# The first half of the first weight tile loaded and split in two pieces, and nine unread products in place of eleven

### What is the reference?

```
h = x
u = rmsnorm(h, norm_g[0]);  h = h + dsa_mixer(u, a_w_in, a_w_out)
u = rmsnorm(h, norm_g[1]);  h = h + dilated_mixer(u, b_w_in, b_w_out)
return rmsnorm(h, final_g)

dsa_mixer: q, k, v, iq, ik, iw, z = split(u @ w_in)
  score = sum over heads of relu(iq . ik) * iw ; keep the 128 best keys of each query
  o = softmax(q . k over the kept keys) . v ;  return (o * silu(z)) @ w_out
```

### What was edited?

The first 128 columns of tile 0 (block 0, with the gains in them) are loaded by a DMA of their own, with a semaphore of its own; the other 384 columns of the half follow in a second DMA. ACT and DVE split the two pieces apart. DVE takes the second piece after `u_lo` of block 0. The counts that the engines wait for rise by one, since there is one piece more; TensorE waits for the first piece before block 0 and for the second before block 1. `WARM` falls from 11 to 9.

```
-WARM, WARM_BANK = 11, 7
+WARM, WARM_BANK = 9, 7
+        first_block_landed = sem("first_block_landed")
+        first, rest = slice(0, P), slice(P, D_MODEL // 2)
         def hi_count(g):
-            return g + 3
+            return g + 4
             if g < 3:
-                eng.wait_ge(early_lo_ready, 3 + g)
+                eng.wait_ge(early_lo_ready, 4 + g)
-            load_half(0, one, halves_landed[0])
+            load_half(0, first, first_block_landed)
+            load_half(0, rest, halves_landed[0])
             load_x(1)
             load_half(1, one, halves_landed[1])
...
-                high_step(G_IK, at, ALL, 1, 1)
+                high_step(G_IK, at, ALL, 1 + at, 1 + at)
-                high_step(G_IQ[0], at, CHOOSING, 2, 2)
+                high_step(G_IQ[0], at, CHOOSING, 3, 3)
-                high_step(G_IK, at, ALL, 1 + late, 1 + late)
-                high_step(G_IQ[0], at, CHOOSING, 2 + late, 2 + late)
+                high_step(G_IK, at, ALL, 2 + late, 2 + late)
+                high_step(G_IQ[0], at, CHOOSING, 3 + late, 3 + late)
...
-            split_half(0, one, halves_landed[0])
+            split_half(0, first, first_block_landed)
+            split_half(0, rest, halves_landed[0])
...
-            dve.wait_ge(halves_landed[0], 16)
+            dve.wait_ge(first_block_landed, 16)
             dve.tensor_copy(gain[:, :], w_raw[:, 0, G_AT:G_AT + 2 * KT]).then_inc(gain_ready, 1)
             dve.wait_ge(gain_ready, 1)
             dve.wait_ge(x_landed[0], 16)
             dve.tensor_scalar(u_hi[:, 0, :], h[:, 0, :], gain[:, 0:1], None, ALU.mult).then_inc(first_hi_ready, 1)
-            split_early(0, one, 1)
+            split_early(0, first, 1)
             dve.wait_ge(first_hi_ready, 1)
             u_part(0, 0)
+            split_early(0, rest, 2)
             first_u(1)
-            split_early(1, one, 2)
+            split_early(1, one, 3)
...
-            split_early(0, other, 3)
-            split_early(1, other, 4)
+            split_early(0, other, 4)
+            split_early(1, other, 5)
-            split_early(2, slice(0, D_MODEL), 5, third_raw)
+            split_early(2, slice(0, D_MODEL), 6, third_raw)
```

### What does the profiler show before the change?

How to read it: one execution, slowest core, us unless ns; L and a number is a source line. 1 busy time by engine, 2 the same in 40 slices (tenths; PEclk the granted TensorE clock), 3 DMA queues, 4 the chain that set the end, 5 groups by cost and what they waited for, 6 DMA issues and landing times.

```text
span 924.0 us, 13297 instructions
## 1 busy us (share of the span) xinstructions
PE 915.2 (99%) x4732; PEld 791.9 (86%) x4732; DVE 648.5 (70%) x1458; ACT 434.9 (47%) x806; POOL 551.4 (60%) x413
## 2 busy tenths in 40 slices
PE   9999999999999999999999999999999999999997
PEld 8898888888888888888888898989898888988886
DVE  7898898677767751147878786888878787875213
ACT  6665323455555643253543545353543545453335
POOL 2676544555555554457666776667666677674544
PEclk9999999999999999999999999999999999999999
DMA  9322332111111123222222212222222221222322
GB/s 331 122 103 78 115 110 94 46 46 48 68 46 46 50 88 114 92 91 69 92 93 92 91 58 80 93 85 76 69 92 92 92 73 72 84 92 69 136 69 92
DMA packets 24114, 82.00 MB, mean 89 GB/s; under 512 B 2672, under 2 KB 2928, under 8 KB 24048
## 3 DMA queue, kind: packets, MB, share of 16 engines
q1 hardware_dynamic: 23760, 80.62, 24.8%
q10 hardware_dynamic: 288, 0.52, 0.2%
HBM read 79.04 MB, written 2.10 MB: 88 GB/s over the span
## 4 chain that ended last, share of the span: by engine, by line
PE 88%; DVE 5%; POOL 2%; DMA 2%; ACT 1%; issue 1%; SPq 1%; ACTq 0%; DVEq 0%; POOLq 0%
PE ps L366 15%; PE ps L368 15%; PE ps L367 15%; PE ps L527 3%; PE ps L526 3%; PE ps L525 3%; PE ps L401 3%; PE ps L400 3%; PE ps L399 3%; PE ps L515 3%; PE ps L517 3%; PE ps L516 3%; PE ps L464 2%; PE ps L451 2%; PE ps L452 2%; PE ps L453 2%
## 5 line engine op out<-in xcount | busy, mean ns | idle before, releaser
L1487 POOL TENSOR_TENSOR w_lo<-w_raw,w_hi 128x1024 fp32r<-128x1024 f32 x136 | 328.9, 2424 | 173.1 <-ACT w_hi L731 172.5
L366 PE MATMUL ps<-u_hi,w_hi 128*128 128x512 f32 (+1 forms) x712 | 275.7, 387 | 0.4 <-POOL w_lo L1487 0.2
L368 PE MATMUL ps<-u_hi,w_lo 128*128 128x512 f32 (+1 forms) x712 | 274.8, 386 | 0.0
L367 PE MATMUL ps<-u_lo,w_hi 128*128 128x512 f32 (+1 forms) x712 | 274.5, 386 | 0.0
L366 PEld LDWEIGHTS ps<-u_hi,w_hi 128*128 128x128 f32 x712 | 133.7, 188 | 26.3 <-DVE u_lo L1088 0.6
L368 PEld LDWEIGHTS ps<-u_hi,w_lo 128*128 128x128 f32 x712 | 133.7, 188 | 25.8
L367 PEld LDWEIGHTS ps<-u_lo,w_hi 128*128 128x128 f32 x712 | 133.8, 188 | 25.4
L731 ACT ACTIVATE w_hi<-w_raw 128x1024 fp32r<-128x1024 f32 x136 | 141.6, 1053 | 28.5 <-DMA w_raw<-weights 18.6
L1267 DVE STREAM_TRANSPOSE bias_a<-neg_s 32x320 f32<-32x320 f32 x240 | 120.7, 503 | 25.2 <-POOL neg_s L1534 22.1
L1544 POOL TENSOR_TENSOR pT_both<-bias_a,pT_both 128x896 fp32r<-128x896 f32 (+1 forms) x30 | 46.6, 1574 | 70.5 <-ACT pT_both L859 70.5
L839 ACT ACTIVATE probs<-neg_s,neg_max 128x128 f32<-128x128 f32 (+3 forms) x128 | 70.5, 552 | 33.5 <-DVE neg_max L1249 33.5
(11 more groups left out here) (231 smaller groups left out, 1750.1 us busy)
## 6 DMA issues: line engine op xcount, KB each, us to landing
w_raw<-weights SPq DMA_DIRECT2D x136, 512.0 KB, 3.2
gated<-x_rows SPq DMA_DIRECT2D x4, 512.0 KB, 8.4
h<-x_turned SPq DMA_DIRECT2D x7, 256.0 KB, 6.1
out<-gated SPq DMA_DIRECT2D x6, 256.0 KB, 2.0
w_raw<-weights SPq DMA_DIRECT2D x4, 256.0 KB, 5.1
table<-rope_tables SPq DMA_DIRECT2D x2, 512.0 KB, 7.6
neg_s<-weights SPq DMA_DIRECT2D x1, 512.0 KB, 7.3
table<-last_gains SPq DMA_DIRECT2D x1, 512.0 KB, 4.1
```

Source lines behind the costliest of these rows:

```text
L366: pe.matmul(out, w_hi[:, g % SLOTS, blk], u_hi[:, k, tokens], start=(at == 0), stop=False)
L367: pe.matmul(out, w_hi[:, g % SLOTS, blk], u_lo[:, k, tokens], start=False, stop=False)
L368: last = pe.matmul(out, w_lo[:, g % SLOTS, blk], u_hi[:, k, tokens], start=False, stop=(at == KT - 1))
L1487: pool.tensor_tensor(w_lo[:, g % SLOTS, :], w_raw[:, g % 2, :], w_hi[:, g % SLOTS, :].bitcast(F32), ALU.subtract).then_inc(w_lo_ready, 1)
```

### How fast was the old version?

| | |
|---|---|
| median of three runs | 925.44 us |
| span of the profiled execution (first to last instruction) | 924.0 us |
| PE busy | 915.2 us, 99% |
| PE weight loads busy | 791.9 us |
| DVE, ACT, POOL busy | 648.5, 434.9, 551.4 us |
| moved by DMA | 82.00 MB, 89 GB/s over the span |

### What happened to the run time?

The edit hardly moved the run time (+0.14%).

The changed kernel took 926.57 us (median of 21 runs, 925.64 to 929.92); the kernel before, timed beside it, 925.49 (21 runs, 924.63 to 926.89). The medians lie 1.1 us or 0.12% apart; the ratio of the means is 1.0014, 95% interval 1.0008 to 1.0020, or 1.3 us. That is slower, within the 0.2% that the prediction called no change, and six times the 0.17 us that it summed up. The profiled execution has a span of 926.1 us, 2.1 above that of before; it took 927.91 itself, so it is one of the long ones and has to be read as such. Two runs in all that follows, one of e12 (1006.7 us) and one of the kernel before beside e5 to e8 (1004.4 us), were in a much slower state of the chip and count in no median here.

What follows compares the result with a forecast made beforehand. It took the chain through the x_rows DMA to bound the kernel before 40.38 us, then TensorE. Span 924.0, start 0, DMA +0.17, unread products 0 gave 924.2; with 1.4 around it 925.6 us, 8 in 10 range 924.6 to 926.9.

Steps and rivals of the forecast that it cites:

- the forecast itself: Whole kernel: nothing gained at the start, a little lost from the DMA; 925.6 us, own range 925.3 to 926.0, chance 0.60.
- the rival of the clock: Start: a gap in TensorE's work delays the clock's rise to 2.4 GHz; 926.8 or 927.9 us, chance 0.12.
- the sum: Whole kernel: profiled span 924.0, start 0, DMA +0.17, fewer unread products 0; span 924.2, with 1.4 around it 925.6 us.
- its own sign of being wrong: Wrong if ACT's last square stands as it did and the end has moved by more than 0.3 us.
- The start's gain: Tile 0, block 0: the third product starts 0.48 us earlier; used up before 7.92 us, worth nothing at the end.
- The loads behind the second DMA: h block 1, tile 1 and all behind issued 0.47 us later; product of 7.92 at most 0.2 us late, end unaffected.
- The DMA stream: Loads up to the last x_rows: one issue more shifts its landing by 0 to 0.47 us, taken as +0.17 at the end.
- the instruction fetch: Fourth x_rows: the fetch comes later and misses it, landing 0.93 us earlier; 0.59 counts, 924.85 us, chance 0.22.
- The gap of 0.4 us: TensorE idle from 4.91 to 5.33 us, between the last unread product and the first real one.
- TensorE's room: Wait for the diagonals before the spread: TensorE was 0.59 us too early, so a loss up to that is absorbed.

Runs made afterwards that it cites:

- e12: Changed kernel with the second piece issued by SP behind h block 1 and tile 1's first half: 927.7 against 925.69 us, ratio 1.0021.
- e5: Changed kernel, both splits and nine unread products, but the half loaded by one DMA as before: 925.71 against 925.63 us.
- e8: Changed kernel with six more unread products between tile 0's block 1 and tile 1's first product: 926.72 against 925.63 us.
- e1: The changed kernel again, no edit, for a second profile: 926.89 against 925.82 us, ratio 1.0011.
- e2: Kernel before with nine unread products instead of 11, loads and splits as before: 925.92 against 925.82 us.
- e7: Changed kernel with POOL's w_lo of tile 5 made to wait for DVE's diagonals: 926.24 against 925.63 us.
- e4: Kernel before with only the load cut in two DMAs (128 and 384 columns), splits unchanged, eleven unread products: 926.31 against 925.82 us.
- e3: Changed kernel's loads and splits, but eleven unread products: 926.48 against 925.82 us, ratio 1.0008.
- e9: Kernel before with the identity load (64 KB, rows of 512 bytes) moved to second place in the queue: 925.84 against 925.69 us.
- e6: Changed kernel with the second piece issued by ACT behind h block 0 instead of by SP: 925.83 against 925.63 us.
- e10: Changed kernel with the second piece issued by ACT and POOL's w_lo of tile 5 behind the diagonals: 926.61 against 925.69 us.

### Why was the prediction right, and where it was wrong?

The number held: 926.57 lies in 924.6 to 926.9, and no change by 0.2%, a little on the slow side, was right. But it lies outside the 925.3 to 926.0 of the forecast itself and inside the wide range only by what the rival of the clock had added at its upper end; that part is luck. The mechanism of the forecast was half right, and the sum was mis-sized. By its own sign of being wrong it was wrong: the last square starts at 24.29 (24.36 in e1) and not at 24.7 to 25.0, and yet the end moved by 1.1 us, and TensorE didn't wait 0.5 us or more for the diagonals.

**The start's gain: right in its end, half the size.** 0.48 us was forecast for the third product, 0.9 came, since `h` block 0, which the forecast left at 4.74, landed at 3.88; it reached nothing. e5 and e2 show the part that was costed at nothing (both splits, nine products): within 0.1 us of before.

**The loads behind the second DMA: the step that failed.** The prediction bounded their lateness by one issue, 0.47 us, and looked only at `h` block 1, which in fact wasn't late (ACT's `u_hi` of block 1 started at 5.21 against 5.51). It did not follow tile 1's first half, which stands next in the queue. That had 0.45 us of cover: it landed at 6.04, its product started at 7.92, and from landing to product it takes 1.43 us. A load late by the bound of 0.47 would have cost next to nothing. It landed at 6.97 to 7.61 in five of the six profiles with the two pieces at the head of SP's queue (e7: 6.53), 0.9 to 1.6 us late, up to three times the bound; less the cover, the product was 0.48 to 1.12 us late. e4 shows it with no work of the engines changed. The bound took the stream's speed for given; the speed itself fell.

**The DMA stream: right sign, four times too small.** 0.17 us was taken, about 0.65 measured on the first engine through with the first `x_rows`. The term of the sum itself, the landing of the last `x_rows`, moved the other way in the changed kernel and in e1 (24.27 and 24.34 against 24.72), for the reason under the instruction fetch below. Where the fetch met the stream, in e3 and e4, ACT's last square starts at 25.11 and 25.00, and their spans are 0.7 and 0.5 us above that of before; in e4 the diagonals decide the start of the spread, in e3 TensorE was as late as they.

**The clock: a rival that got 0.12 and happened in at least 8 of 21 runs.** Those eight have a mean granted clock of 0.997 or less and a median of 927.7; the other thirteen 926.42, against 925.49. The seven that read 0.999, and so exclude it, have 926.24. So even without it 0.7 to 0.9 us are lost. But it didn't happen for the reason given. The gap of 0.4 us ahead of the first product wasn't there: the last unread product starts at 4.84 and the first real one at 4.92 (in e2 there is one of about 0.2 us, and it costs nothing). The products at 5.49, 5.75 and 5.99 stand 0.26 and 0.24 us apart, so the clock was up, and it fell at 9.0 after the wait for tile 1. That the rival's 926.8 and 927.9 lie near the median and near the profiled 927.91 is chance (and the 926.8 was added onto 925.6, the 927.9 onto 925.44); its way of pricing held, (12.4 - 9.0)/2 = 1.7 us lost and 0.59 given back at the spread. What else the fall needs isn't shown. Nine of the 32 runs of the changed kernel (with e1) read 0.997 or less, none of the 22 of e3 and e4, which have eleven unread products, though e3's profile has almost the same wait for tile 1 (products at 6.87 and 8.21; changed kernel 6.78 and 8.32). An earlier start of TensorE makes that wait longer, so the two products that are gone may have a part in it together with the late load. No run here separates this: e7, with nine, has no such run either. The Trainium skill, "TensorE: Matmul & The Clock Gate", section "What's actually happening", ties the clock to recent activity; both profiles with a low stretch agree, each after one with 2.07 or 1.67 us busy of 3.3.

**The instruction fetch: it came later, and gained nothing.** The packet of 22.38 us came at 24.30 in the changed kernel, at 23.60 in e1; in both it did not delay the last `x_rows`, which landed at 24.27 and 24.34 in spite of the late stream (24.72 before). The reason given isn't borne out: with nine unread products and nothing else (e2) it came at 21.87, half a microsecond earlier, and met the last `x_rows`. The gain was forecast at 0.59 us, TensorE's room; TensorE was later than that by itself, so it didn't count. In e3, e4 and e8 the fetch came at 20 to 21 us and met the second `x_rows`. Where it was met, an `x_rows` landed 0.8 to 1.6 us later than the 1.28 us from one to the next ask for; it shifts with small edits.

**What stays open.** Why the stream slows between 4 and 8 us when the first half is cut in two on SP's queue. In the changed kernel's profile a dozen packets of 2 KB take 0.5 to 1.4 us, nearly all from 4.3 us on, where the median later is 0.08; in the kernel before most of them begin at 5.1 us, they reach 0.9 us and are over at 7.2. e8 has one such packet in that time and is slow all the same, so they don't explain it. One DMA more at the head (e9) or short rows alone (e6) isn't enough either. Also open: how much of the 0.7 to 0.9 us is TensorE's wait for tile 1 and how much the stream and the fetch, since each profile shows another mixture, why these loads do little harm in the profile of e7, and why e6 and e10 differ.

### What carries over to other kernels?

A piece loaded ahead so that the first product can start pays only if what starts earlier is joined to the end, and if the loads behind it have cover for what it does to them; follow each of them to its first reader, not only the next one. A queue of DMAs that is full and nearly just in time can react to one more small DMA with more than its issue time (here up to 1.6 us against 0.47), so bound its cost by the speed of the stream as well. And a wait of a microsecond early on can cost twice: once itself, and once in a clock that falls after it.

### What did the runs show of the hardware?

- With one DMA of 256 KB cut in 64 and 192 KB at the head of a queue of loads, the rate between 4 and 8 us fell from 336 to 265 GB/s (263 to 302 in the five other profiles with these loads); the first 64 KB landed at 3.49, where the whole 256 KB had landed at 4.56.
- The granted clock fell to 0.50 for 3.4 us after TensorE had waited 1.03 us for tile 1 and been busy 2.07 of 3.3 us (in e12 within a wait of 1.97 us, after 1.67 busy of 3.3); with six unread products in the gap (e8) no run read a mean of 0.997 or less.
- An instruction packet of 16 KB takes 0.9 to 1.7 us of a DMA engine, 1.03 for the one of 22.38 us in the kernel before. In eight of the fourteen profiles an `x_rows`, spread over all 16, landed 0.8 to 1.6 us late with one beside it; in e1 and e7 one that began 0.7 and 0.9 us before the landing delayed nothing.
- A `v_lo` of DVE that takes 0.35 us alone took 2.49 us when POOL's 2.39 us instruction had begun 0.05 us before it, and ended 0.15 us after that; without the overlap four of them took 1.13 us.
